# A mixture-of-experts kernel: gate-up weights of most experts in one 8 MB load

## The chip, the core and the metric

The kernel runs on one core of a Trainium2 chip. Its engines are TensorE (PE: matrix products into PSUM), VectorE (DVE), ScalarE (ACT), GpSimd (POOL) and SyncE (SP). Here SyncE only waits for events and issues the DMAs that bring weights from the chip's memory (HBM) into SBUF; a core's DMAs run on 16 DMA engines. The metric is the device time of one execution in microseconds. MB and KB of loads are binary (a load of 4 MB has 4,194,304 bytes); GB/s are decimal.

## What is computed

One transformer block of 256 tokens with width 1024, in float32: two attention branches (a latent one and a sparse one), their gated sum as a residual, then a mixture of 32 experts, of which each token takes the best 4, and a last RMSNorm. The part that matters here is the mixture. For each expert e, with its tokens xb gathered:

```python
h = xb @ w_gate_up[e] + b_gate_up[e]
gate = jnp.minimum(h[:, :D_EXPERT], SWIGLU_LIMIT)
lin = jnp.clip(h[:, D_EXPERT:], -SWIGLU_LIMIT, SWIGLU_LIMIT)
glu = gate * jax.nn.sigmoid(SWIGLU_ALPHA * gate)
return ((lin + 1.0) * glu) @ w_down[e] + b_down[e]
```

w_gate_up[e] is 1024 x 2048 (8 MB) and w_down[e] is 1024 x 1024 (4 MB). All 32 experts are computed, so 384 MB of expert weights have to come from HBM.

## The kernel before

The first 327 us are the attention and the routing; during them the weights of the first expert and a half are already loaded. Then the 32 experts follow one another, 64 token slots each. For every expert TensorE runs: the gate-up product (`gate_up`, 64 matmuls in four steps of 16, one for each 2 MB of weights), then `until_act_turned` (gather of the next expert's tokens, scatter of the previous expert's result, some transposes), then the down product (`down`, twice 16 matmuls, 2 MB of weights each). In the profile the gate-up matmuls are those of L1220 and the down matmuls those of L1245.

Weights live in a ring of ten places of 2 MB in SBUF (`places`, 20 MB of it; `place_at(n)` gives the place of load number n). An expert is six numbers: n = 6e to 6e+3 are the four quarters of gate-up, 6e+4 and 6e+5 the two halves of down. (Load 5 and load 16 go to an eleventh place that is used twice only, in w_sum_mem.) A place becomes free when TensorE has used what is in it. TensorE signals that with semaphores, one for each step of the expert: `USED` = [load_used0, load_used1, load_used2, h_done, load_used4, y_ps]. A wait for USED[3] at i means that i experts are through with their gate-up product, and a wait for USED[5] at i that i experts are through with their down product. A load into a place n needs the use of n - 10, so the gate-up weights of expert e lie on places that held quarters 2 and 3 and the down halves of expert e - 2.

SyncE issues all weight loads in one order, expert by expert, gate-up ahead of down, and stands at each wait until it is met. There are three kinds of load before the change:

- experts 0 to 4: single loads of 2 MB (`item_load`, L513). A gate-up quarter then has rows of 16 KB, one for each of the 128 partitions.
- experts 5 to 29, in a hardware loop of five experts (five rounds): three double loads of 4 MB (`double_load`, L545), two for gate-up and one for down. A double load fills two neighbouring places, and its 128 rows are 32 KB long. The first gate-up load of expert i waits for USED[3] at i - 1 (expert i - 2 through with gate-up), the second for USED[5] at i - 1 (expert i - 2 done), the down load for USED[1] at i (expert i - 1 through with two quarters).
- experts 30 and 31 by a list written out: gate-up of both in double loads, then the four halves of down in single loads, the last one split into two of 1 MB (`half_of_down`, L519).

TensorE waits for a double load once, at the first of its two steps. At the end it takes the two last experts together (`two_last_items`): gate-up 30, gate-up 31, then the down products.

In HBM, gate-up weights have rows of 8 KB (2048 numbers), and the view `gu_v` gives partition p four neighbouring rows for each half h: 32 KB in one piece, with 32 KB from one partition to the next.

Of the kernel before, what the change touches and what calls it, by code (L numbers as in the profile page):

```python
# [20 lines left out]
N_EXPERTS = 32  # L21
# [4 lines left out]
P = 128  # L26
# [23 lines left out]
RING = 6  # L50
# [24 lines left out]
def hybrid_block_kernel(nc, x, x_turned, w_in, lora_gain_turned, w_uq, w_ukv, w_o_mla, w_o_dsa,  # L75
# [10 lines left out]
    out_v = out.rearrange("b (t p) d -> p (b t) d", p=P)  # L86
    wr_v = w_router.rearrange("a (k p) n -> p (a k) n", p=P)

    gu_v = w_gate_up.rearrange("a e (h p k) n -> (a e) h p k n", h=2, k=4)
    dn_v = w_down.rearrange("e p (h k n) -> e h p k n", h=2, k=4)  # L90
    bdn_v = b_down.rearrange("a e n -> (a e) n")

# [18 lines left out]

    LOADS, PLACES, PERIOD = 6, 10, 5
    GU_LOADS = 4
    FIRST_DOUBLE, BEFORE_LAST = 5, N_EXPERTS - 2
    TAIL = LOADS * BEFORE_LAST
    freed = [UNIT[u][0] for u in ("oa1", "oa0", "ob1", "ob0", "wo1", "wo0")]
    LAST_FRONT = {UNIT[u][0]: READER[u] for u in ("oa1", "oa0", "ob1", "ob0", "wo1", "wo0")}
    EARLY, GATES, QUERIES, LATE = RING, RING + 1, RING + 2, RING + 3
# [40 lines left out]
    with ExitStack() as ctx:  # L159
# [254 lines left out]
        def place_at(n):  # L414

            if n in (LOADS - 1, LOADS + PLACES):
                return ONCE
            return ORDER[(n - (n >= LOADS) - (n > LOADS + PLACES)) % PLACES]

        def landed_at(n, again=0):  # L420

            s = place_at(n)
            uses = sum(place_at(o) == s for o in range(n + 1))
            return s, (loaded[s] if s < RING else 0) + 16 * uses + 16 * (LOADS * PERIOD // PLACES) * again

        def second_landed(n):

            s = place_at(n)
            singles = sum(place_at(o) == s for o in range(LOADS * FIRST_DOUBLE))
            return s, (loaded[s] if s < RING else 0) + 16 * (singles + 1)  # L430

        def over_extra(eng, prepare, item, n_extra, finish=lambda: None):

# [42 lines left out]
        def _(sp):  # L476
# [38 lines left out]
            def half_of_down(n, half, done):  # L515

                rows = place[place_at(n)].rearrange("p (k n) -> p k n", k=4)[:, 2 * half:2 * half + 2, :]
                src = dn_v[n // LOADS:n // LOADS + 1, 1, :, 2 * half:2 * half + 2, :].rearrange("e p k n -> p (e k) n")
                sp.dma_start(rows, src).then_inc(done, 16)  # L519
# [27 lines left out]

            def double_item(i, n, e):

                sp.wait_ge(USED[3], i - 1)  # L550
                double_load(place_at(n), 0, e)
                sp.wait_ge(USED[5], i - 1)
                double_load(place_at(n + 2), 2, e)
                sp.wait_ge(USED[1], i)
                double_load(place_at(n + 4), 4, e)

            second = LOADS + PLACES - 5
            sp.wait_ge(first_half_used, 1)
# [1 line left out]
            sp.wait_ge(USED[0], 1)  # L560
            half_of_down(second, 1, second_half_loaded)
            for n in range(second + 1, LOADS * FIRST_DOUBLE):
                i, j = divmod(n - (PLACES + 1 if n <= LOADS + 2 * PLACES else PLACES), LOADS)
                sp.wait_ge(USED[j], i + 1)
                item_load(place_at(n), n % LOADS, slice(n // LOADS, n // LOADS + 1))
            with sp.Fori(0, (BEFORE_LAST - FIRST_DOUBLE) // PERIOD) as m:
                for k in range(PERIOD):
                    i = m * PERIOD + (k + FIRST_DOUBLE)
                    double_item(i, LOADS * (k + FIRST_DOUBLE), bass.ds(m * PERIOD + (k + FIRST_DOUBLE), 1))


            def tail_place(n):
                return place_at(TAIL + n)

            def tail_load(n, j, e):
                item_load(tail_place(n), j, slice(e, e + 1))

            e = BEFORE_LAST
            sp.wait_ge(USED[3], e - 1)
            double_load(tail_place(0), 0, slice(e, e + 1))  # L580
            sp.wait_ge(USED[5], e - 1)
            double_load(tail_place(2), 2, slice(e, e + 1))
            sp.wait_ge(USED[1], e)
            double_load(tail_place(4), 0, slice(e + 1, e + 2))
            sp.wait_ge(USED[3], e)
            double_load(tail_place(6), 2, slice(e + 1, e + 2))
            sp.wait_ge(USED[4], e)
            tail_load(8, 4, e)
            sp.wait_ge(USED[5], e)
            tail_load(9, 5, e)  # L590
            sp.wait_ge(USED[0], e + 1)
            tail_load(10, 4, e + 1)
            sp.wait_ge(USED[1], e + 1)
            half_of_down(TAIL + 11, 0, place_loaded[tail_place(11)])
            half_of_down(TAIL + 11, 1, last_half_loaded)

            def extra(g, k, q):
# [277 lines left out]
        def _(pe):  # L875
# [387 lines left out]
                act_turned(i, BY)  # L1263
                turn_rows(i + 1)

            def item(i, at, again=0, extra=False, double=False):

                if extra:
                    bias(i)

                def landed(j):
                    s, value = landed_at(at + j, again)
                    if not (double and j % 2):
                        pe.wait_ge(place_loaded[s], value)
                    if at + j == 2 * LOADS - 1:
                        pe.wait_ge(second_half_loaded, 16)
                    return place[s]

                gate_up(i, landed, first=(at == 0))
                until_act_turned(i, extra)  # L1280
                pe.wait_ge(actT_sb, i + 1)
                for h in range(2):
                    down(landed(GU_LOADS + h), h)

            def two_last_items():

                def landed(n, second=False):
                    s, value = second_landed(TAIL + n) if second else landed_at(TAIL + n)
                    pe.wait_ge(place_loaded[s], value)
                    return place[s]  # L1290

                def of_pair(n):
                    return place[place_at(TAIL + n)] if n % 2 else landed(n)

                a, b = BEFORE_LAST, N_EXPERTS - 1
                gate_up(a, lambda j: of_pair(j))
                until_act_turned(a)
                gate_up(b, lambda j: of_pair(GU_LOADS + j))
                pe.wait_ge(actT_sb, a + 1)
                down(landed(8), 0)  # L1300
                act_turned(b, BM)
                down(landed(9, second=True), 1)
                pe.wait_ge(actT_sb, b + 1)
                down(landed(10), 0, BG, ACT_T_LAST)
                scatter_previous(b)
                gates_out(b)
                w = landed(11, second=True)
                down_rows(w, 1, range(0, 2), BG, ACT_T_LAST)
                pe.wait_ge(last_half_loaded, 16)
                down_rows(w, 1, range(2, 4), BG, ACT_T_LAST).then_inc(y_ps, 1)  # L1310

            for i in range(FIRST_DOUBLE):
                item(i, LOADS * i)
            with pe.Fori(0, (BEFORE_LAST - FIRST_DOUBLE) // PERIOD) as m:
                for k in range(PERIOD):
                    item(m * PERIOD + (k + FIRST_DOUBLE), LOADS * (k + FIRST_DOUBLE), again=m, double=True)
            n_extra = load_n_extra(pe)
            two_last_items()

# [12 lines left out]

            with pe.If(n_extra < 1):
                last_scatter(0)
            over_extra_by_period(pe, prepare, lambda g, k, q: item(q + N_EXPERTS, LOADS * (N_EXPERTS + k), g, extra=True, double=True), n_extra,
                                 lambda: last_scatter(n_extra))


# [657 lines left out]
def laid_out(np, inputs):  # L1996

    a = {name: np.asarray(v) for name, v in inputs.items()}
    w_in, uq = by_rows(a["w_in"][0]).copy(), by_rows(a["w_uq"][0]).reshape(P, Q_LORA // P, HEADS, MLA_QK)
    a["x_turned"] = np.concatenate([a["norm_attn_g"][0].reshape(KD, P).T, by_rows(a["x"][0].T).reshape(P, -1)], 1)  # L2000
    a["lora_gain_turned"] = np.concatenate([a[n][0].reshape(-1, P).T for n in ("q_lora_g", "kv_lora_g")], 1)
    a["ffn_gain_turned"] = a["norm_ffn_g"][0].reshape(KD, P).T
    pairs = w_in[:, :, C_QKV:C_QKV + 2 * HEADS * HD].reshape(P, KD, HEADS, 2, 2, HD // 2)
    w_in[:, :, C_QKV:C_QKV + 2 * HEADS * HD] = pairs.transpose(0, 1, 2, 4, 3, 5).reshape(P, KD, -1)
    a["w_in"] = np.concatenate([w_in[:, :, c:c + w].reshape(P, -1) for _, c, w in IN_UNITS], 1)
    a["w_uq"] = np.concatenate([uq[..., 0:HD].reshape(P, -1), uq[..., HD:].reshape(P, -1)], 1)
    a["w_ukv"] = np.concatenate([by_rows(a[n][0]).reshape(P, -1) for n in ("w_uk", "w_uv")], 1)
    for n in ("w_o_mla", "w_o_dsa", "w_out"):
        w = by_rows(a[n][0])
        a[n] = np.concatenate([w[:, :, c * COLS:(c + 1) * COLS].reshape(P, -1) for c in range(2)], 1)  # L2010
    a["w_down"] = a["w_down"][0].reshape(N_EXPERTS, 2, P, 4 * D_MODEL).transpose(0, 2, 1, 3).reshape(N_EXPERTS, P, -1)
    a["b_gate_up"] = a["b_gate_up"][0].reshape(N_EXPERTS, 2, 2, COLS).transpose(1, 0, 2, 3).reshape(P, COLS)
    return a

# [25 lines left out]
```

## Time and profile before

| | us |
|---|---|
| median of 3 runs | 1239.38 |
| lowest and highest run | 1236.62, 1239.89 |
| the profiled execution | 1239.57 |
| its span, first to last instruction | 1237.7 |
| TensorE busy | 1197.5 (97% of the span) |
| weight queue (q1), share of 16 DMA engines' span | 85.6% |
| mean clock granted to TensorE, share of full | 0.989 |

The profile is one execution of the program. Its page gives busy time of each engine, the span in 40 slices of 30.9 us, and the chain of work that ended last: from the last instruction back, at each step to whatever released it. A chain that goes through "DMA places<-in_w_gate_up" had to wait for such a load at that time. Times are counted from the first instruction. Matmuls are pipelined, so TensorE's busy share says little; its waits say more.

### The profile page before, as it was taken

What the parts mean: (1) busy time and instruction counts of PE and PEld (TensorE: products, weight loads), DVE (VectorE), ACT (ScalarE), POOL (GpSimd) and SP (SyncE); (2) the same over time, 40 slices, a digit from 0 to 9 for tenths busy, and PEclk for the clock granted to TensorE, in tenths of its full rate; (3) what the DMA queues carried; (4) which work ended last, traced back from release to release, by engine and by line L of the source; (5) the groups of instructions that cost most, each with busy time, mean ns of one, the idle gap of its engine ahead of it and who ended that gap; (6) DMA issues with size and microseconds to landing.
All of it is one profiled execution on the core that took longest, in us unless ns stands there. A gap on an engine that the chain in (4) does not pass through costs nothing.

```text
span 1237.7 us, 12987 instructions
## 1 busy us (share of the span) xinstructions
PE 1197.5 (97%) x5278; PEld 515.9 (42%) x5278; DVE 343.9 (28%) x747; ACT 214.1 (17%) x385; POOL 1.8 (0%) x8
## 2 busy tenths in 40 slices
PE   9999999999999999999999989999999999999987
PEld 6778655444433333333333333333333333333332
DVE  2347677877421111112111111111111111111112
ACT  3230222201311111111111111111111111111102
POOL 0000000000000000000000000000000000000000
PEclk9999999999999999999999999999999999999999
DMA  9824232368899999999999999999999999999993
GB/s 378 344 111 181 100 152 112 141 259 339 332 410 431 432 410 435 428 433 431 431 433 431 432 432 431 432 432 430 433 430 433 431 433 431 433 430 434 428 428 162
DMA packets 24929, 453.19 MB, mean 366 GB/s; under 512 B 4096, under 2 KB 4480, under 8 KB 7616
## 3 DMA queue, kind: packets, MB, share of 16 engines
q1 hardware_dynamic: 21744, 448.74, 85.6%
q10 hardware_dynamic: 3152, 3.99, 1.0%
q8 instruction: 24, 0.39, 0.1%
q14 instruction: 9, 0.07, 0.0%
HBM read 451.67 MB, written 1.05 MB: 366 GB/s over the span
## 4 chain that ended last, share of the span: by engine, by line
PE 71%; DMA 27%; DVE 1%; ACT 0%; issue 0%; DVEq 0%; SPq 0%; ACTq 0%
DMA places<-in_w_gate_up 27%; PE bank L1220 21%; PE bank L1245 13%; PE bank L1031 11%; PE bank L896 7%; PE bank L1180 4%; PE bank L1161 3%; PE bank L1189 2%; PE bank L931 2%; PE bank L1172 1%; PE bank L908 1%; PE bank L890 1%; PE bank L1237 1%; PE bank L1152 1%; PE bank L1080 1%; PE bank L1065 0%
## 5 line engine op out<-in xcount | busy, mean ns | idle before, releaser
L1220 PE MATMUL bank<-places,mem_lt 128*64 128x512 f32 x2048 | 460.4, 606 | 25.2 <-DMA places<-in_w_gate_up 24.1
L1220 PEld LDWEIGHTS bank<-places,mem_lt 128*64 128x64 f32 x2048 | 148.0, 139 | 331.2 <-issue 288.8
L1245 PE MATMUL bank<-places,roped 128*64 128x512 f32 x960 | 213.0, 595 | 0.0
L1894 DVE TENSOR_SCALAR places<-bank 128x512 f32<-128x512 f32 x32 | 22.1, 692 | 682.1 <-PE bank L1220 682.1
L1245 PEld LDWEIGHTS bank<-places,roped 128*64 128x64 f32 x960 | 66.2, 137 | 123.6 <-issue 120.0
L818 ACT ACTIVATE roped<-places 128x512 f32<-128x512 f32 x32 | 20.2, 630 | 445.9 <-DVE places L1894 445.9
L1180 PE MATMUL bank<-rot_b,misc 64*128 64x512 f32 x264 | 65.6, 615 | 0.7 <-ACT rot_b L828 0.7
L1031 PE MATMUL bank<-places 128*128 128x512 f32 x144 | 64.2, 594 | 0.7 <-ACT places L642 0.7
L1161 PE MATMUL bank<-mem_v,misc 128*64 128x512 f32 x256 | 60.4, 592 | 0.0
L896 PE MATMUL bank<-places 128*128 128x256 f32 x256 | 55.5, 379 | 0.0
L828 ACT ACTIVATE rot_b<-bank 128x512 f32<-128x512 f32 x32 | 19.1, 598 | 203.1 <-PE bank L1245 203.1
L896 PEld LDWEIGHTS bank<-places 128*128 128x128 f32 x256 | 48.6, 190 | 6.9 <-issue 0.3
L1180 PEld LDWEIGHTS bank<-rot_b,misc 64*128 64x128 f32 x264 | 22.7, 186 | 43.1 <-issue 41.5
L1031 PEld LDWEIGHTS bank<-places 128*128 128x128 f32 x144 | 26.6, 190 | 31.0 <-issue 30.0
L818 ACT ACT_TABLE_LOAD x30 | 38.5, 1283 | 0.5
L642 ACT ACTIVATE places<-bank 128x512 f32<-128x512 f32 (+1 forms) x41 | 21.8, 548 | 82.2 <-PE bank L890 34.0
L823 ACT ACTIVATE roped<-bank 128x512 f32<-128x512 f32 x31 | 18.5, 598 | 93.6 <-PE bank L1237 93.6
L1889 DVE COPY misc<-bank 128x256 f32<-128x256 f32 x32 | 13.6, 425 | 73.9 <-PE bank L1152 73.9
L716 ACT ACTIVATE places<-places,negmax 128x128 f32<-128x128 f32 (+1 forms) x32 | 14.3, 447 | 114.6 <-DVE negmax L1638 114.6
L1161 PEld LDWEIGHTS bank<-mem_v,misc 128*64 128x64 f32 x256 | 18.3, 137 | 36.8 <-issue 36.8
L1189 PE MATMUL bank<-roped,rot_a 64*128 64x512 f32 x128 | 32.9, 591 | 0.0
L1172 PE MATMUL bank<-cst,mem_lt 128*128 128x128 f32 x128 | 23.1, 303 | 3.9
(232 smaller groups left out, 878.1 us busy)
## 6 DMA issues: line engine op xcount, KB each, us to landing
places<-in_w_gate_up SPq DMA_DIRECT2D x54, 4096.0 KB, 37.8
places<-in_w_down SPq DMA_DIRECT2D x25, 4096.0 KB, 38.9
places<-in_w_gate_up SPq DMA_DIRECT2D x20, 2048.0 KB, 11.6
places<-in_w_in SPq DMA_DIRECT2D x10, 2048.0 KB, 7.4
places<-in_w_down SPq DMA_DIRECT2D x10, 2048.0 KB, 13.3
places<-in_w_o_mla SPq DMA_DIRECT2D x2, 2048.0 KB, 10.1
places<-in_w_o_dsa SPq DMA_DIRECT2D x2, 2048.0 KB, 9.3
places<-in_w_out SPq DMA_DIRECT2D x2, 2048.0 KB, 10.7
```

The costliest lines, as they stand in the source:

```text
L642: ins = nc.scalar.activation(dst, src, ACT.Copy)
L818: nc.scalar.activation(SG, GC, ACT.Sigmoid, scale=SWIGLU_ALPHA).then_inc(sig, 1)
L896: last = nc.tensor.matmul(o, lhs(k), rhs(k), start=(k == 0), stop=(k == kk - 1))
L931: ins = nc.tensor.matmul(bank[TILE[f"lat{c}{t}"][0]][:, 0:LATC], HT[:, k, tok(t)], w[:, c * LATC:(c + 1) * LATC], start=(k == 0), stop=(k ...
L1031: last = nc.tensor.matmul(o[:, :], lhs[:, k, :], w[:, k, :], start=(k == 0), stop=(k == 3))
L1161: last = nc.tensor.matmul(BM[SLOTS * h:SLOTS * (h + 1), :], GP[:, t, :], HN[:, t, h * COLS:(h + 1) * COLS], start=(t == 0), stop=(t == T - 1))
L1172: last = nc.tensor.transpose(BM[:, k * P:(k + 1) * P], rows[:, k, :], ident)
L1180: ins = nc.tensor.matmul(bank[2 * t + h][:, :], PGT[half, tok(t)], Y[half, :], start=False, stop=stop)
L1189: ins = nc.tensor.matmul(b[:, :], PICK[half, :], BIAS[half, :], start=True, stop=False)
L1220: ins = nc.tensor.matmul((BG, BL)[n // 2][SLOTS * (n % 2):SLOTS * (n % 2 + 1), :], lhs, w[:, a + n * COLS:a + (n + 1) * COLS], start=False ...
L1245: ins = nc.tensor.matmul(o[SLOTS * n:SLOTS * (n + 1), :], act_t[:, k, SLOTS * h:SLOTS * (h + 1)], w[:, a:a + COLS], start=(h == 0 and k == ...
L1894: nc.vector.tensor_scalar(GC, BG[:, :], SWIGLU_LIMIT, None, ALU.min).then_inc(clipped, 1)
```

## The change

The host now lays w_gate_up out so that each partition's eight rows of an expert lie together, 64 KB in one piece. Experts 6 to 28 are loaded by double_item. Where the four places of an expert's gate-up weights are neighbours (`in_one`: (6e - 2) mod 10 is at most 6, true for four experts of five: all but 10, 15, 20 and 25), they come in one load of 8 MB with 128 rows of 64 KB, which waits for USED[5] at i - 1 only. Experts 10, 15, 20 and 25 keep two gate-up loads of 4 MB. Down stays one load of 4 MB. Expert 5 and experts 29, 30 and 31 are loaded by single loads of 2 MB, each waiting for its own place (`freed_by`); the order of 30 and 31 is as before. The loop has four rounds (experts 6 to 25), and 26 to 28 are written out after it, as is TensorE's part of them and of 29. TensorE waits once for an 8 MB load, ahead of all 64 matmuls. The bytes loaded and the matmuls are the same.

```diff
-    gu_v = w_gate_up.rearrange("a e (h p k) n -> (a e) h p k n", h=2, k=4)
+    gu_v = w_gate_up.rearrange("e p (h k n) -> e h p k n", h=2, k=4)
...
-    FIRST_DOUBLE, BEFORE_LAST = 5, N_EXPERTS - 2
+    FIRST_DOUBLE, LAST_DOUBLE, BEFORE_LAST = 6, N_EXPERTS - 4, N_EXPERTS - 2
+    ROUNDS = (LAST_DOUBLE + 1 - FIRST_DOUBLE) // PERIOD
     TAIL = LOADS * BEFORE_LAST
+    TAIL_ORDER = [(BEFORE_LAST + e, j) for part in (range(0, GU_LOADS), range(GU_LOADS, LOADS))
+                  for e in range(2) for j in part]
...
+        def in_one(n):
+
+            e = n // LOADS
+            return FIRST_DOUBLE <= e <= LAST_DOUBLE and (LOADS * e - 2) % PLACES + GU_LOADS <= PLACES
+
+        def signals(n):
+
+            e, j = divmod(n, LOADS)
+            if in_one(n):
+                return j in (0, GU_LOADS)
+            return n % 2 == 0 or not (FIRST_DOUBLE <= e <= LAST_DOUBLE or e >= N_EXPERTS)
...
             def double_item(i, n, e):
 
-                sp.wait_ge(USED[3], i - 1)
-                double_load(place_at(n), 0, e)
-                sp.wait_ge(USED[5], i - 1)
-                double_load(place_at(n + 2), 2, e)
+                if in_one(n):
+                    sp.wait_ge(USED[5], i - 1)
+                    s = place_at(n)
+                    rows = places[:, home[s]:home[s] + GU_LOADS * RINGW].rearrange("p (k n) -> p k n", k=KD)
+                    sp.dma_start(rows, w_gate_up[e, :, :].rearrange("e p (k n) -> p (e k) n", k=KD))\
+                        .then_inc(place_loaded[s], 16)
+                else:
+                    sp.wait_ge(USED[3], i - 1)
+                    double_load(place_at(n), 0, e)
+                    sp.wait_ge(USED[5], i - 1)
+                    double_load(place_at(n + 2), 2, e)
                 sp.wait_ge(USED[1], i)
                 double_load(place_at(n + 4), 4, e)
...
+            for e in range(FIRST_DOUBLE + PERIOD * ROUNDS, LAST_DOUBLE + 1):
+                double_item(e, LOADS * e, slice(e, e + 1))
+            for n in range(LOADS * (LAST_DOUBLE + 1), LOADS * N_EXPERTS):
+                e, j = TAIL_ORDER[n - TAIL] if n >= TAIL else divmod(n, LOADS)
+                freed_by(n)
+                if n < LOADS * N_EXPERTS - 1:
+                    item_load(place_at(n), j, slice(e, e + 1))
+            half_of_down(TAIL + 11, 0, place_loaded[place_at(TAIL + 11)])
             half_of_down(TAIL + 11, 1, last_half_loaded)
...
                 def landed(j):
                     s, value = landed_at(at + j, again)
-                    if not (double and j % 2):
+                    if signals(at + j):
                         pe.wait_ge(place_loaded[s], value)
...
+    a["w_gate_up"] = a["w_gate_up"][0].reshape(N_EXPERTS, 2, P, -1).transpose(0, 2, 1, 3).reshape(N_EXPERTS, P, -1)
```

SyncE's queue at the entry to the loop. In a row, 128x4096 is a load of 2 MB, 128x8192 of 4 MB, 128x16384 of 8 MB; behind "waits" stand the semaphores. Before (the last two single loads of expert 4, then expert 5 and the start of 6):

```order
L513 DMA places<-in_w_down 128x4096 [waits load_used0]
L513 DMA places<-in_w_down 128x4096 [waits load_used1]
L566 UNCONDITIONAL_BRANCH
L566 ISA
L545 ISA [waits h_done]
L545 DMA places<-in_w_gate_up 128x8192
L545 ISA [waits y_ps]
L545 DMA places<-in_w_gate_up 128x8192
L545 ISA [waits load_used1]
L545 DMA places<-in_w_down 128x8192
L545 ISA [waits h_done]
L545 DMA places<-in_w_gate_up 128x8192
```

After (expert 5, then expert 6 as the first of the loop):

```order
L523 DMA places<-in_w_gate_up 128x4096 [waits load_used2]
L523 DMA places<-in_w_gate_up 128x4096 [waits h_done]
L523 DMA places<-in_w_gate_up 128x4096 [waits load_used4]
L523 DMA places<-in_w_gate_up 128x4096 [waits y_ps]
L523 DMA places<-in_w_down 128x4096 [waits load_used0]
L523 DMA places<-in_w_down 128x4096 [waits load_used1]
L587 UNCONDITIONAL_BRANCH
L587 ISA
L564 ISA [waits y_ps]
L564 DMA places<-in_w_gate_up 128x16384
L555 ISA [waits load_used1]
L555 DMA places<-in_w_down 128x8192
```

The wait for h_done ahead of a first half of gate-up is gone, and all of it stands behind the wait for y_ps; expert 5 has six waits in place of three.

SyncE's queue behind the loop. Before, experts 30 and 31:

```order
L545 DMA places<-in_w_gate_up 128x8192 [waits h_done]
L545 DMA places<-in_w_gate_up 128x8192 [waits y_ps]
L545 DMA places<-in_w_gate_up 128x8192 [waits load_used1]
L545 DMA places<-in_w_gate_up 128x8192 [waits h_done]
L513 DMA places<-in_w_down 128x4096 [waits load_used4]
```

After, the end of expert 28 and expert 29:

```order
L564 DMA places<-in_w_gate_up 128x16384 [waits y_ps]
L555 DMA places<-in_w_down 128x8192 [waits load_used1]
L523 DMA places<-in_w_gate_up 128x4096 [waits load_used2]
L523 DMA places<-in_w_gate_up 128x4096 [waits h_done]
L523 DMA places<-in_w_gate_up 128x4096 [waits load_used4]
L523 DMA places<-in_w_gate_up 128x4096 [waits y_ps]
```

Gate-up weights of the last experts now come in quarters, each behind a wait of its own.

## Rows read from the trace of the kernel before

**Rows 1.** The page: DMA's busy tenths in 40 slices, GB/s, shares of the chain.
```profile
DMA  9824232368899999999999999999999999999993
GB/s 378 344 111 181 100 152 112 141 259 339 332 410 431 432 410 435 428 433 431 431 433 431 432 432 431 432 432 430 433 430 433 431 433 431 433 430 434 428 428 162
...
PE 71%; DMA 27%; DVE 1%; ACT 0%; issue 0%; DVEq 0%; SPq 0%; ACTq 0%
```

**Rows 2.** The chain, 840 to 1240 us: start us, us, what.
```profile
888.72 7.09 PE bank L1220 x32
...
909.19 37.77 DMA places<-in_w_gate_up
947.00 8.78 PE bank L1220 x32
...
1180.77 8.54 PE bank L1220 x32
...
1196.18 13.95 PE bank L1220 x64
```

**Rows 3.** The chain, 320 to 700 us.
```profile
435.63 13.73 PE bank L1220 x64
...
462.57 13.73 PE bank L1220 x64
...
489.51 13.73 PE bank L1220 x64
...
678.28 35.51 DMA places<-in_w_gate_up
```

**Rows 4.** Timeline of SyncE's queue: start of the first, us to the last's end.
```profile
422.65 13.51 SPq L545 DMA_DIRECT2D places<-in_w_gate_up  x2
442.69 0.33 SPq L545 DMA_DIRECT2D places<-in_w_down  x1
449.56 13.52 SPq L545 DMA_DIRECT2D places<-in_w_gate_up  x2
```

**Rows 5.** Loads issued at 422.65, 435.83, 442.69 and 462.75: size, us to landing.
```profile
places<-in_w_gate_up SPq DMA_DIRECT2D x1, 4096.0 KB, 16.2
...
places<-in_w_gate_up SPq DMA_DIRECT2D x1, 4096.0 KB, 14.8
...
places<-in_w_down SPq DMA_DIRECT2D x1, 4096.0 KB, 17.6
...
places<-in_w_gate_up SPq DMA_DIRECT2D x1, 4096.0 KB, 17.0
```

**Rows 6.** DMA from 104 to 105 us: packets moved, and the load issued.
```profile
DMA packets 0, 0.00 MB, mean 0 GB/s; under 512 B 0, under 2 KB 0, under 8 KB 0
...
places<-in_w_in SPq DMA_DIRECT2D x1, 2048.0 KB, 7.2
```

**Rows 7.** Stretches: us, busy of each engine, PEclk, DMA share, GB/s (last).
```profile
370.00:430.00 60.00, 59.62 (x284) 22.45 (x284) 11.20 (x28) 10.40 (x15) 0.00 (x0) 1.00 1.01 429
470.00:670.00 200.00, 199.11 (x938) 72.36 (x934) 32.04 (x75) 31.35 (x44) 0.00 (x0) 1.00 1.00 431
...
408.00:435.00 27.00, 26.87 (x128) 9.75 (x126) 4.17 (x10) 4.30 (x6) 0.00 (x0) 1.00 1.02 435
435.00:462.00 27.00, 26.87 (x130) 9.76 (x128) 4.17 (x10) 4.30 (x6) 0.00 (x0) 1.00 0.97 405
...
1122.40:1125.60 3.20, 3.20 (x10) 0.96 (x8) 0.00 (x0) 0.00 (x0) 0.00 (x0) 0.50 1.00 430
```

**Rows 8.** TensorE's timeline: gate-up matmuls that waited, in brackets the wait.
```profile
859.57 7.09 PE L1220 MATMUL bank<-places,mem_lt 128*64 128x512 f32 x32 [1.99 <-DMA places<-in_w_gate_up]
...
1092.73 7.09 PE L1220 MATMUL bank<-places,mem_lt 128*64 128x512 f32 x32 [0.30 <-DMA places<-in_w_gate_up]
1121.88 8.78 PE L1220 MATMUL bank<-places,mem_lt 128*64 128x512 f32 x32 [1.99 <-DMA places<-in_w_gate_up]
...
1180.77 8.54 PE L1220 MATMUL bank<-places,mem_lt 128*64 128x512 f32 x32 [2.57 <-DMA places<-in_w_gate_up]
```

More of the change, by code:

```diff
@@ L418, in place_at @@
             return ORDER[(n - (n >= LOADS) - (n > LOADS + PLACES)) % PLACES]
+        def in_one(n):
[6 more added lines that the diff above has]
+            return n % 2 == 0 or not (FIRST_DOUBLE <= e <= LAST_DOUBLE or e >= N_EXPERTS)
         def landed_at(n, again=0):
             s = place_at(n)
[L423 to L430, printed above, removed]
+            uses = sum(place_at(o) == s and signals(o) for o in range(n + 1))
+            later = sum(place_at(o) == s and signals(o) for o in range(n + 1, n + 1 + LOADS * PERIOD))
+            return s, (loaded[s] if s < RING else 0) + 16 * uses + 16 * later * again
         def over_extra(eng, prepare, item, n_extra, finish=lambda: None):
@@ L548, in double_item, with freed_by @@
             def double_item(i, n, e):
-                sp.wait_ge(USED[3], i - 1)
-                double_load(place_at(n), 0, e)
-                sp.wait_ge(USED[5], i - 1)
-                double_load(place_at(n + 2), 2, e)
+                if in_one(n):
[9 more added lines that the diff above has]
+                    double_load(place_at(n + 2), 2, e)
                 sp.wait_ge(USED[1], i)
                 double_load(place_at(n + 4), 4, e)
+            def freed_by(n):
+                i, j = divmod(n - (PLACES + 1 if n <= LOADS + 2 * PLACES else PLACES), LOADS)
+                sp.wait_ge(USED[j], i + 1)
             second = LOADS + PLACES - 5
@@ L562, in _ @@
             for n in range(second + 1, LOADS * FIRST_DOUBLE):
-                i, j = divmod(n - (PLACES + 1 if n <= LOADS + 2 * PLACES else PLACES), LOADS)
-                sp.wait_ge(USED[j], i + 1)
+                freed_by(n)
                 item_load(place_at(n), n % LOADS, slice(n // LOADS, n // LOADS + 1))
-            with sp.Fori(0, (BEFORE_LAST - FIRST_DOUBLE) // PERIOD) as m:
+            with sp.Fori(0, ROUNDS) as m:
                 for k in range(PERIOD):
@@ L569, in _ @@
                     double_item(i, LOADS * (k + FIRST_DOUBLE), bass.ds(m * PERIOD + (k + FIRST_DOUBLE), 1))
[L572 to L594, printed above, removed]
+            for e in range(FIRST_DOUBLE + PERIOD * ROUNDS, LAST_DOUBLE + 1):
+                double_item(e, LOADS * e, slice(e, e + 1))
+            for n in range(LOADS * (LAST_DOUBLE + 1), LOADS * N_EXPERTS):
+                e, j = TAIL_ORDER[n - TAIL] if n >= TAIL else divmod(n, LOADS)
+                freed_by(n)
+                if n < LOADS * N_EXPERTS - 1:
+                    item_load(place_at(n), j, slice(e, e + 1))
+            half_of_down(TAIL + 11, 0, place_loaded[place_at(TAIL + 11)])
             half_of_down(TAIL + 11, 1, last_half_loaded)
@@ L1264, in until_act_turned, with item @@
                 turn_rows(i + 1)
-            def item(i, at, again=0, extra=False, double=False):
+            def item(i, at, again=0, extra=False):
                 if extra:
@@ L1285, in two_last_items, with landed @@
             def two_last_items():
-                def landed(n, second=False):
-                    s, value = second_landed(TAIL + n) if second else landed_at(TAIL + n)
+                def landed(n):
+                    s, value = landed_at(TAIL + n)
                     pe.wait_ge(place_loaded[s], value)
                     return place[s]
-                def of_pair(n):
-                    return place[place_at(TAIL + n)] if n % 2 else landed(n)
                 a, b = BEFORE_LAST, N_EXPERTS - 1
-                gate_up(a, lambda j: of_pair(j))
+                gate_up(a, lambda j: landed(j))
                 until_act_turned(a)
-                gate_up(b, lambda j: of_pair(GU_LOADS + j))
+                gate_up(b, lambda j: landed(GU_LOADS + j))
                 pe.wait_ge(actT_sb, a + 1)
@@ L1301, in two_last_items @@
                 act_turned(b, BM)
-                down(landed(9, second=True), 1)
+                down(landed(9), 1)
                 pe.wait_ge(actT_sb, b + 1)
@@ L1306, in two_last_items @@
                 gates_out(b)
-                w = landed(11, second=True)
+                w = landed(11)
                 down_rows(w, 1, range(0, 2), BG, ACT_T_LAST)
@@ L1313, in _ @@
                 item(i, LOADS * i)
-            with pe.Fori(0, (BEFORE_LAST - FIRST_DOUBLE) // PERIOD) as m:
+            with pe.Fori(0, ROUNDS) as m:
                 for k in range(PERIOD):
-                    item(m * PERIOD + (k + FIRST_DOUBLE), LOADS * (k + FIRST_DOUBLE), again=m, double=True)
+                    item(m * PERIOD + (k + FIRST_DOUBLE), LOADS * (k + FIRST_DOUBLE), again=m)
+            for i in range(FIRST_DOUBLE + PERIOD * ROUNDS, BEFORE_LAST):
+                item(i, LOADS * i)
             n_extra = load_n_extra(pe)
@@ L1334, in _ @@
                 last_scatter(0)
-            over_extra_by_period(pe, prepare, lambda g, k, q: item(q + N_EXPERTS, LOADS * (N_EXPERTS + k), g, extra=True, double=True), n_extra,
+            over_extra_by_period(pe, prepare, lambda g, k, q: item(q + N_EXPERTS, LOADS * (N_EXPERTS + k), g, extra=True), n_extra,
                                  lambda: last_scatter(n_extra))
```

## The prediction

> **What bounds the kernel now.** I read the page first: the slices of the span and the chain that ended last [rows 1]. From slice 12 on (340 us) the DMA digits stand at 9 and the rate at 410 to 435 GB/s, while TensorE is busy for 97% of the span, so either could be the bound. The chain gives TensorE 71% and the gate-up loads 27%. In order of time it splits [rows 2, 3]: from 327 us to 678 it runs through TensorE alone, one expert after another, each 26.94 us (gate-up at 435.63, 462.57, 489.51), and from 678 to 1180.8 two experts take 58.3 us (888.72 to 947.00), and the chain then stands for 35 to 38 us at a time at in_w_gate_up (37.77 at 909.19). An expert's weights are 12.58 million bytes; at the 431 to 432 GB/s of full stretches [rows 1, 7] that is 29.1 us, 9.71 for each third (4 MB, 4,194,304 bytes). So the DMA is always slower than TensorE (29.1 against 26.94); TensorE only lives on a lead for the first thirteen experts. The DMA is the bound from the first expert on, and whatever leaves it idle after 350 us comes back at the end. The last stretch is TensorE's again: the second half of expert 30's gate-up weights lands at 1180.7, and from there to the end nothing waits for a load [rows 2].
>
> **Part 1, the hole ahead of expert 6 (what is added).** Before, expert 6's gate-up weights are asked for in two 4 MB loads. SyncE issues the first at 449.56, when TensorE has finished expert 4's gate-up, and the second at 462.75 (449.56 + 13.52 - 0.33), when expert 4's second down half is used at 462.57 [rows 3, 4]. The queue at that moment is not empty: expert 5's down load, issued at 442.69, lands 17.6 us later, at 460.3; the two gate-up loads follow it, 9.7 each, the second at 479.7 (462.75 + 17.0) [rows 5], and down 6 behind them at 489.4. After the change all 8 MB wait for the later of the two events and are issued at 462.75, while all that was asked for before has landed by 460.3 or a little earlier. (Earlier, because expert 5's six single loads wait for finer events: before, there was already a small hole, for the 4 MB load issued at 435.83 landed at 450.6, 11.8 after its predecessor at 438.9, not 9.7.) So the 16 engines run dry, wait for TensorE, and start anew.
> What a start from an empty queue costs: a 2 MB load issued between 104 and 105 us, when not one packet moved, landed after 7.2 us [rows 6], where the same load in a full queue takes half of 9.7 to 9.8, 4.9. The start costs 2.3. The 8 MB then land at 462.75 + 2 x 9.71 + 2.3 = 484.5, against 479.7: +4.8. Upper bound: the small hole cost 2.1 (11.8 less 9.7) although the queue was not quite empty; if a start with longer rows costs that much more, +6.9. Lower bound: +2.4, the bare time from 460.3 to 462.75. I take +5.3, near the measured start, with some of the second. TensorE does not feel it at once: it needs these weights only at 489.51. Down 6 was issued long before the 8 MB land, and the load for expert 7, issued at 489.6, comes before down 6 lands (484.5 + 9.7 = 494.2), so there is no second hole: from there TensorE frees places every 26.94 us and the DMA wants one set every 29.1.
>
> **Part 2, longer rows (what is removed).** 256 rows of 32 KB become 128 of 64 KB in 19 experts (6 to 28 without 10, 15, 20, 25). The same doubling can be read from the trace: 16 KB rows run at 429 GB/s, 32 KB rows at 431 to 432 [rows 7], that is 9.78 against 9.71 for 4 MB, 0.07 for 128 rows fewer. A gate-up load of 64 KB rows has 128 rows fewer: 0.074 x 18 (those after the hole and up to expert 28) = 1.3, and 1.4 with expert 6's own. Bounds: 0 if each row is still moved in two pieces, 2.8 if twice as much. I take -1.4. The instructions saved on SyncE (one issue of 0.33 us per expert) cost nothing before and bring nothing: SyncE mostly waits. Beside this row stands a rule of the Trainium skill (DMA: Bandwidth & Descriptors, "Where 436 GB/s comes from"): the ports carry 435 GB/s. By it the gain of an estimate at the ceiling would be 0.7% of 18 loads of 19.4 us, 2.5, instead of 1.3.
>
> **Part 3, TensorE starts an expert only when all 8 MB are there (what is moved).** While the DMA is the bound this is hidden: TensorE needs 26.94 us for an expert and has 29.1. Its waits now stand in one piece of 2.1 us ahead of the expert. Only the last expert so loaded counts, 28. Before, the second half of its gate-up weights lands at 1121.8 (the matmuls that waited for it begin at 1121.88), experts 29 and 30 follow at the DMA's pace, and TensorE is through with gate-up 30 at 1189.3 (1180.77 + 8.54) [rows 2, 8]: 67.5 us behind that landing. After, TensorE begins gate-up 28 at its landing and goes on without a wait, since the single loads of 29 to 31 run ahead: 29's last quarter lands 29.2 us after 28's weights, and is needed at 26.94 + 10.3 = 37.2. So gate-up 30 ends 2 x 26.94 + 13.73 = 67.6 behind the landing: +0.1. The finer loads at the end, which could have saved half of 7 us of gate-up 30 behind its landing, save nothing, because TensorE is no longer waiting there. The rest of the tail (gate-up 31 at 1196.18, the down products, scatter, norm) is unchanged, and its loads land in time: ten times 4 MB behind gate-up 28 take 97 to 98 us, and the last MB is needed some 101 us behind it.
> The clock: the trace has 17 waits such as those in [rows 8]: of the eleven of 1.9 to 2.6 us seven were followed by 32 matmuls in 8.5 to 8.8 us and four by 7.09, the six of 0.3 us never slower than 7.09; the granted clock of such a pair is the lower of its two levels, 1.2 GHz, for some 3.4 us ([rows 7]: 0.50 of full speed from 1122.4 to 1125.6). One such fall costs 1.7 (8.78 against 7.09). Between experts that hides in the 2.1 us of wait (0.4 remain, and the next expert then begins unharmed), but at expert 28 it goes into the end. Expert 26 follows a long wait (25 comes in halves, so its waits gather to 4.3 us) and falls, 27 then not, 28 again likely: +1.7, with 0 as the other end.
>
> **Part 4, expert 5 and the tail in single loads.** 4 MB in 16 KB rows take 0.07 more; expert 5 that is 0.2, and lies ahead of the hole, so it is hidden. Those of 29 to 31 lie behind the landing that counts. Zero.
>
> **Sum.** 5.3 - 1.4 + 0.1 + 1.7 = +5.7 us. The profiled execution took 1239.57 (span 1237.7 and 1.9 around it), which is 0.2 over the median of the three runs, 1239.38. Forecast 1239.57 + 5.7 = 1245.3 us. With the bounds of each term: 2.4 - 2.8 + 0.1 + 0 = -0.3 to 6.9 - 0 + 0.1 + 1.7 = +8.7; the middle of the forecast's own case is 1243.1 to 1247.5.
>
> **Rivals.**
> (a) Within 0.3% (up to 1243.1; 0.3% is 3.7 us, about what a measurement of this kernel can tell from no change). The hole costs 4.8 and the clock doesn't fall at expert 28: 4.8 - 1.4 + 0.1 = +3.5, 1243.1; or the start of the 8 MB is cheaper. For it: some waits of 1.98 us left the clock alone [rows 8]. Against: the event that releases the load is fixed by TensorE. 25%.
> (b) Faster. The hole is there, but 64 KB rows run so much better that they pay for it. It decides at 5.7 + 3.7 = 9.4 us, 2.7% of 18 loads of 19.4 us, thus 443 GB/s. Against it: the best full stretch, 408 to 435 us, moved 435 [rows 7]. Just past that point the time is 1235 us. 6%.
> (c) The 64 KB rows run slower. Each percent costs 3.5 us; the slowest stretch near a full queue, 435 to 462 us, had 405 GB/s, 6% less [rows 7], which for all 18 would be 21 us: 1267. The pitch between rows in memory goes from 32 to 64 KB; 32 shows no loss, and no row shows 64. 6%. A rule of the Trainium skill bears on it (DMA: Bandwidth & Descriptors, "Latency and other measured facts"): row pitches at large powers of two slow copies down, 207 GB/s at 512 KiB against 214 with a padded pitch, about half at 4 MiB; as an estimate, the 3% of 512 KiB would be 11 us here.
> (d) TensorE becomes the bound in the last group, because the clock stays low for twice as long: an expert of 26.94 + 3.4 = 30.3 against 29.1, 1.2 for each of 26 and 27 and 1.7 more at 28: +4, 1249.5. 6%.
> The forecast itself: 57%. The edit does what it says: SyncE's row of 128 x 16384 shows it, and PE waits once for 32 matmuls.
>
> **Numbers.** 1241 to 1250 holds the forecast's case, the upper part of (a) (17%) and (d), 80%. Faster 6%, within 0.3% 25%, slower 69% (57 + 6 + 6).
>
> **What would show it.** In the profile after: the GB/s slices dip once near 456 to 466 us, down to 0 for some us; the 8 MB load of expert 6 lands about 22 us after its issue; later loads land 19.35 apart plus 9.7; TensorE's waits begin at expert 9 (about 571 us) instead of 14 and stand ahead of 64 matmuls; behind gate-up 28's landing there is no wait for a load. The prediction is wrong if the dip is missing, if gate-up loads run away from 432 GB/s by over 1%, or if TensorE waits again in experts 29 to 31.

## The result, and the profile after

The changed kernel takes 1244.32 us (median of 7 runs, 1243.82 to 1244.67) against 1239.38 (median of 7, 1236.62 to 1240.13): ratio 1.0043, 95% interval 1.0032 to 1.0053. It is slower, and clear of the 0.3%. The profiled execution took 1244.67 us with a span of 1242.7, 5.0 over the span before.

Page of the changed kernel: TensorE's clock and DMA's busy share in tenths, GB/s in 40 slices, and the shares of the chain.

```profile
PEclk9999999999999999999999999999989999999999
DMA  9834232368899989999999999999999999999994
GB/s 374 339 116 178 101 152 112 146 252 344 329 412 429 427 340 437 419 429 431 435 439 439 422 428 433 427 439 431 429 441 430 439 425 436 435 427 422 428 428 189
...
PE 76%; DMA 22%; DVE 1%; ACT 0%; issue 0%; DVEq 0%; SPq 0%; ACTq 0%
```

Slice 15 (435 to 466 us) moves 340 GB/s where [rows 1] has 410 for the same slice, and there is no other such dip after 350 us. Against the 432 GB/s of a full stretch, 92 less for 31.07 us is 2.9 million bytes, for which the DMA needs 6.6 us; the kernel before lost 22 GB/s, or 1.6 us, in that slice. (The digit 9 of the same row in slices 16 to 39 says that nothing else stopped it.) The chain now goes through TensorE for 76% and through loads for 22%.

Timeline of SyncE's queue in the changed kernel around it: start, us to the last's end, what.

```profile
419.65 16.97 SPq L523 DMA_DIRECT2D places<-in_w_gate_up  x4
439.73 3.76 SPq L523 DMA_DIRECT2D places<-in_w_down  x2
463.40 0.36 SPq L564 DMA_DIRECT2D places<-in_w_gate_up  x1
470.25 0.34 SPq L555 DMA_DIRECT2D places<-in_w_down  x1
```

This answers to [rows 4]: between 443.5 and 463.4 nothing is asked for. Stretches of the changed kernel, columns as in [rows 7]:

```profile
456.00:459.00 3.00, 3.00 (x16) 1.05 (x16) 0.39 (x3) 0.60 (x1) 0.00 (x0) 1.00 0.40 169
459.00:464.00 5.00, 5.00 (x26) 1.69 (x24) 0.00 (x0) 0.74 (x2) 0.00 (x0) 1.00 0.00 0
...
700.00:1100.00 400.00, 380.07 (x1732) 139.86 (x1730) 58.31 (x140) 60.22 (x84) 0.00 (x0) 0.97 1.00 432
```

For five whole microseconds not a byte moves, while TensorE works at full share: the engines are dry and TensorE does not notice yet. The load that ends it, issued at 463.40, in the view of DMA issues (us to landing last):

```profile
places<-in_w_gate_up SPq DMA_DIRECT2D x1, 23.1
```

It lands at 463.40 + 23.1 = 486.5, where the second half landed at 479.7 before [rows 5].

TensorE's timeline in the changed kernel, gate-up matmuls with their waits, answering to [rows 8]:

```profile
544.77 13.95 PE L1226 MATMUL bank<-places,mem_lt 128*64 128x512 f32 x64 [0.76 <-DMA places<-in_w_gate_up]
573.99 13.95 PE L1226 MATMUL bank<-places,mem_lt 128*64 128x512 f32 x64 [2.06 <-DMA places<-in_w_gate_up]
632.16 15.49 PE L1226 MATMUL bank<-places,mem_lt 128*64 128x512 f32 x64 [4.07 <-DMA places<-in_w_gate_up]
661.22 13.95 PE L1226 MATMUL bank<-places,mem_lt 128*64 128x512 f32 x64 [0.36 <-DMA places<-in_w_gate_up]
...
1126.56 13.95 PE L1226 MATMUL bank<-places,mem_lt 128*64 128x512 f32 x64 [1.90 <-DMA places<-in_w_gate_up]
```

The waits begin at expert 8 (544.77) and stand ahead of all 64 matmuls. Experts 11 and 12 begin 661.22 - 632.16 = 29.06 us apart, against 888.72 - 859.57 = 29.15 before: the longer rows. (From expert 11 to 28 the mean is (1126.56 - 632.16) / 17 = 29.08, since every fifth pair is 29.15 apart here too.) Expert 28 begins at 1126.56, and its matmuls take 13.95, so the clock did not fall there. The chain from then on:

```profile
1126.56 13.95 PE bank L1226 x64
...
1153.72 13.73 PE bank L1226 x64
...
1180.66 13.73 PE bank L1226 x64
...
1201.27 13.95 PE bank L1226 x64
```

No piece of it is a load. Gate-up 30 ends at 1180.66 + 13.73 = 1194.4; before, 1189.3 [rows 2].

### The profile page after: what moved, and what is told of

It is laid out like the page before. It is cut to its first block, busy times and chain, and to the rows that moved or that the text cites. A ratio compares the mean times of both kernels' runs of the same rounds, so it can differ in the third digit from the quotient of the medians.

```text
span 1242.7 us, 12899 instructions
## 1 busy us (share of the span) xinstructions
PE 1197.5 (96%) x5278; PEld 523.6 (42%) x5278; DVE 343.9 (28%) x747; ACT 214.1 (17%) x385; POOL 1.8 (0%) x8
## 4 chain that ended last, share of the span: by engine, by line
PE 76%; DMA 22%; DVE 1%; ACT 0%; issue 0%; DVEq 0%; SPq 0%; ACTq 0%
PE bank L1226 26%; DMA places<-in_w_gate_up 22%; PE bank L1251 13%; PE bank L1037 11%; PE bank L902 7%; PE bank L1186 4%; PE bank L1167 3%; PE bank L937 2%; PE bank L1195 2%; PE bank L1178 1%; PE bank L914 1%; PE bank L896 1%; PE bank L1243 1%; PE bank L1158 1%; PE bank L1086 1%; PE bank L1071 0%
## 5 line engine op out<-in xcount | busy, mean ns | idle before, releaser
L1226 PEld LDWEIGHTS bank<-places,mem_lt 128*64 128x64 f32 x2048 | 154.6, 139 | 329.1 <-issue 302.9
L1178 PE MATMUL bank<-cst,mem_lt 128*128 128x128 f32 x128 | 23.1, 303 | 4.0
```

The lines of the kernel that those rows point to most:

```text
L1178: last = nc.tensor.transpose(BM[:, k * P:(k + 1) * P], rows[:, k, :], ident)
L1226: ins = nc.tensor.matmul((BG, BL)[n // 2][SLOTS * (n % 2):SLOTS * (n % 2 + 1), :], lhs, w[:, a + n * COLS:a + (n + 1) * COLS], start=False ...
```

## The experiments

Two theories. A, that of the prediction: one hole ahead of expert 6, since the 8 MB load has to wait for TensorE while the queue is short; behind it 8 MB loads are harmless, but one at expert 28 makes TensorE late for the tail. B: 8 MB loads, or rows of 64 KB, cost something wherever they stand. All ratios are to the kernel before, run beside each experiment on the same chip, with 95% intervals.

### The rows alone

Edit of the changed kernel (and the host's line for w_gate_up taken out):

```diff
-    gu_v = w_gate_up.rearrange("e p (h k n) -> e h p k n", h=2, k=4)
+    gu_v = w_gate_up.rearrange("a e (h p k) n -> (a e) h p k n", h=2, k=4)
...
-                    rows = places[:, home[s]:home[s] + GU_LOADS * RINGW].rearrange("p (k n) -> p k n", k=KD)
-                    sp.dma_start(rows, w_gate_up[e, :, :].rearrange("e p (k n) -> p (e k) n", k=KD))\
+                    rows = places[:, home[s]:home[s] + GU_LOADS * RINGW].rearrange("p (h w) -> p h w", h=2)
+                    sp.dma_start(rows, gu_v[e, :, :, :, :].rearrange("e h p k n -> p (e h) (k n)"))\
```

> The changed kernel with its 8 MB loads, waits and order, but w_gate_up laid out as before, so that each 8 MB load has 256 pieces of 32 KB instead of 128 rows of 64 KB. It measures the rows' length alone. Theory A: the hole is the same, pairs of gate-up and down land 29.14 us apart instead of 29.06, and the time is 1.3 to 2 us over the changed kernel, 1245.5 to 1246.5. Rival: the length gives nothing, 1244.3.

Measured: 1245.34 us, ratio 1.0054 (1.0040 to 1.0069); the changed kernel had 1.0043, and 1.0046 when it was measured again. The times alone leave it open, for the intervals overlap. The pace in TensorE's timeline does not (three 8 MB experts in a row):

```profile
805.98 13.95 PE L1226 MATMUL bank<-places,mem_lt 128*64 128x512 f32 x64 [0.48 <-DMA places<-in_w_gate_up]
835.12 13.95 PE L1226 MATMUL bank<-places,mem_lt 128*64 128x512 f32 x64 [1.98 <-DMA places<-in_w_gate_up]
```

29.14 us apart with 256 pieces, 29.06 with 128 rows (the same two experts begin at 806.63 and 835.69 in the changed kernel): 0.08 for an expert. From expert 11 to 28 the mean is 29.15 here against 29.08. So the long rows do help, as much as 16 to 32 KB did. Their 18 to 19 experts are worth 1.4 to 1.5 us.

### Where the 8 MB loads begin

The experiments below use the changed kernel with the first and last expert of the 8 MB loads as numbers of their own, and the loop begun later so that its rounds are alike:

```diff
-            return FIRST_DOUBLE <= e <= LAST_DOUBLE and (LOADS * e - 2) % PLACES + GU_LOADS <= PLACES
+            return FIRST_ONE <= e <= LAST_ONE and (LOADS * e - 2) % PLACES + GU_LOADS <= PLACES
```

`one_from_9`: FIRST_ONE 9, LAST_ONE 28.

> One part undone: experts 6, 7 and 8 get their gate-up weights in two 4 MB loads again, the 8 MB loads begin at expert 9; all else as in the changed kernel. Theory A (the queue runs dry once, ahead of expert 6, because the 8 MB load waits for TensorE): the slices show no dip near 460 us; expert 6's gate-up lands near 478.3 instead of 486.5; rows of 64 KB for 16 experts still give back 1.5 us, and the end still hangs on the landing of gate-up 28. 1236.8 us, or 1238.5 if the clock falls at expert 28: 6 to 7.5 us under the changed kernel. Theory B (8 MB loads cost time wherever they stand): 16 of 19 are still there, so at most a sixth of the loss goes, 1243 to 1244 us.

Measured: 1240.11 us, ratio 1.0011 (1.0001 to 1.0020). Two thirds and more of the loss are gone with 3 of 19 loads, so B is out. The time is 1.6 to 3.3 over what A gave. One part of that is a small hole that is left: the first 8 MB load is issued at 543.15, only 2.4 us before the load ahead of it lands (545.6), and lands 22.9 us later, at 566.0; at the pace of the kernel without such loads (below) it would be 564.6. The other: at expert 28 the clock fell in the profiled execution.

```profile
1120.53 15.65 PE L1229 MATMUL bank<-places,mem_lt 128*64 128x512 f32 x64 [2.12 <-DMA places<-in_w_gate_up]
```

That is the 1.7 us of the prediction's fourth term, which the changed kernel did not pay. Runs from 1238.1 to 1241.6 fit an event that comes in some executions only; that is argued, not shown.

`one_from_7`: FIRST_ONE 7, LAST_ONE 28.

> One expert moved: the 8 MB loads begin at 7 instead of 6, up to 28. Theory A gives the hole by a sum: the load for expert e is issued when expert e - 2 is done (462.4 + 26.94 for each further expert), lands 3.5 + 19.35 later, and without a hole would have landed at 477.2 + 29.1 for each: 9.3 (expert 6, seen), 6.0 (expert 7), 3.8 (8), 1.3 (9, seen as 1.2). So the gate-up weights of 7 land near 512.3 and the time is some 3.2 us under the changed kernel, 1241 us. Theory B (size or rows everywhere): 1/19 of the difference, the same as the changed kernel.

Measured: 1243.20 us, ratio 1.0039 (1.0025 to 1.0053), 0.8 us under the changed kernel measured beside it (1244.00), not 3.2. The hole did what the sum says: issued at 489.02, landed 23.1 later, at 512.1 (512.3 expected). Its sum promised too much, though: it took 9.3 for the changed kernel's hole from an execution that issued the load 1.0 us later (463.40 against 462.43). Beside changed_again (the changed kernel once more, below), where expert 7's weights landed at 514.6, the move was worth 2.5 there. And expert 28 begins at 1124.65 against 1125.52, which leaves 0.9: between the two places 1.6 us were lost again, and most of it in one step. The gate-up load of expert 14, issued at 685.10, landed at 715.8 as it should; the down load behind it, issued at 694.08, landed at 726.9, some 11 us after it and not 9.7. From 722 to 724 us, while that load was arriving, the trace has a packet of the instruction queue (q8) beside the weights' own:

```profile
q1 hardware_dynamic: 36, 0.92, 108.1%
q8 instruction: 1, 0.02, 3.4%
```

Such a packet of code (16 KB) took 3.4% of 16 engines' time for 2 us, which is 1.1 us of one engine. That a load then lands late because one of its 16 engines is late is argued. The coincidence is not one of this trace alone. In the twelve traces, of the loads from 485 us on that were issued at least 3 us before their predecessor landed, 147 had a packet of code between the two landings and 730 had none. Measured against the usual distance for their size (19.35 us for 8 MB, 9.71 for 4 MB, 4.90 for 2 MB), 22 of the 147 landed 0.3 to 1.6 us late; of the 730 none was late by more than 0.12. So all landings that were 0.3 us late or more have a packet of code before them, but most packets bring no such delay, and what decides is open. This kernel has 21 such packets after 400 us, the changed one 16, the kernel before 11; no run changes the code alone.

### No 8 MB load at all, and none at the end

`no_one`: no expert is loaded in one piece; all else as changed.

> No 8 MB load at all: experts 6 to 28 in 4 MB loads (rows of 32 KB, 64 KB apart in memory), 0 to 5 and 29 to 31 in 2 MB loads. Theory A: 1236.0 us, 1.2 over one_9_to_24, because 13 experts lose 0.09 us each of longer rows. Theory B, or long rows that slow the DMA: faster than one_9_to_24. If the wider pitch in memory (64 instead of 32 KB) mattered, it would show as loads further apart than 9.71 us per 4 MB.

Measured: 1235.65 us, ratio 0.9975 (0.9966 to 0.9984), and measured again 1236.06, ratio 0.9977 (0.9967 to 0.9987). Expert 6's second gate-up load, issued at 462.22, took 15.0 us and landed at 477.2, 9.3 before the changed kernel's 486.5. Not all of the 9.3 is the hole. The last load of expert 5 (issued at 443.16 in the changed kernel, at 441.99 here):

```profile
places<-in_w_down SPq DMA_DIRECT2D x1, 2048.0 KB, 16.4
...
places<-in_w_down SPq DMA_DIRECT2D x1, 2048.0 KB, 15.8
```

It landed at 459.5 there and at 457.8 here, so 1.7 had been lost before it. From it to expert 6's weights it is 27.0 us in the changed kernel and 19.4 here: the hole is 7.6. In the kernel before expert 5 landed at 460.3 [rows 5], 0.8 later than in the changed one, so 6.8 of the 7.6 are seen. The pitch of 64 KB between rows costs nothing: TensorE's gate-up matmuls of two experts, one 886.24 and the next 915.40, are 29.16 apart, as before.

`one_9_to_24`: FIRST_ONE 9, LAST_ONE 24.

> As one_from_9, and experts 26 to 28 in two 4 MB gate-up loads, so that 8 MB loads stand in experts 9 to 24 only. Theory A with its third part (an 8 MB load at expert 28 makes TensorE late by a whole gate-up product, which hides what the 2 MB loads of 29 to 31 could save): TensorE is through with gate-up 30 some 4 us behind its last quarter's landing instead of 9, then the down loads bind; 1234.8 us, about 2 to 3.5 under one_from_9. Rival: the 2 MB loads at the end are worth nothing anyway, then the same as one_from_9 within 0.5 us.

Measured: 1236.06 us, ratio 0.9985 (0.9976 to 0.9995), 4.0 us under one_from_9 by the medians and 3.2 by the ratios (0.26%). The only difference is how experts 26 to 28 are loaded, and TensorE's timeline at the end of it shows why:

```profile
1121.02 7.09 PE L1229 MATMUL bank<-places,mem_lt 128*64 128x512 f32 x32 [1.83 <-DMA places<-in_w_gate_up]
1179.70 3.65 PE L1229 MATMUL bank<-places,mem_lt 128*64 128x512 f32 x16 [1.15 <-DMA places<-in_w_gate_up]
1209.07 3.65 PE L1254 MATMUL bank<-places,roped 128*64 128x512 f32 x16 [0.47 <-DMA places<-in_w_down]
1214.08 3.65 PE L1254 MATMUL bank<-places,mem_lt 128*64 128x512 f32 x16 [1.36 <-DMA places<-in_w_down]
```

Now TensorE waits for the last quarter of gate-up 30, has 16 matmuls left behind it instead of 32 or 64, and waits for two down loads as well: the end hangs on the DMA, not on the landing of expert 28. With 8 MB at 28, gate-up 30 began without a wait. From the landing of expert 28 to the end of the span it is 1234.1 - 1121.0 = 113.1 us here and 1242.7 - 1126.5 = 116.2 in the changed kernel, where no clock fell: 3.1 for the late start. That is part 3 of the prediction, shown by taking it out. (In one_from_9 it is 117.9, with 1.7 more for the fall of the clock at 28.)

`double_from_5`: as no_one, with FIRST_DOUBLE 5 (expert 5 in three 4 MB loads, as before the change).

> As no_one, but expert 5 in 4 MB loads as before the change; against the kernel before only the end differs (experts 29 to 31 in 2 MB loads). Theory A: the small hole ahead of expert 5's second gate-up load is back (a landing 11.8 behind the last one, near 450), 2 to 2.5 us over no_one; what is left against the kernel before is the worth of the finer end, 1 to 2 us: ratio 0.9990. Rival: no_one's gain is all the end's, then equal to no_one, 0.9975.

Measured: 1237.72 us, ratio 0.9992 (0.9983 to 1.0002); no_one is 2.0 us faster, as expected (0.17% by the ratios). Its second gate-up load of expert 5, issued at 435.78, took 14.7 us, as in [rows 5], and lands at 450.5. But the step of 11.8 us that was expected is not there: the load ahead of it, issued at 422.60, took 18.2 and landed at 440.8, only 9.7 before. And in the kernel before a packet of code (at 444.0) stands in the step of 11.8, so how much of its 2.1 was a hole is open. The finer end alone is worth 1 us or so, hardly to be told from nothing; the finer expert 5 is worth some 2 by the times, and expert 6's weights land at 479.6 here against 477.2 and 478.3 in the two profiles of no_one.

`one_11_to_24`: FIRST_ONE 11, LAST_ONE 24.

> 8 MB loads in experts 11 to 24 only (12 of them), the rest in 4 MB and 2 MB loads. Theory A: at expert 11 the load is issued (597.2) some 7 us before the one ahead of it lands (604.1), so the engines never run dry: no landing further than 9.8 or 19.5 behind the last one, but for the small ones of the code fetches. 1.1 us under one_9_to_24 and 0.9 (12 x 0.077) under no_one, 1235 us, ratio 0.997. Rival: an 8 MB load costs something of its own, then slower than no_one.

Measured: 1235.62 us, ratio 0.9981 (0.9972 to 0.9990). Once more, beside no_one on one chip:

> no_one once more, side by side with one_11_to_24 on one chip, since the two were measured in different company: ratio 0.9975 again. If long rows are worth what the landings show (0.077 us each), it is 0.9 us behind one_11_to_24_again.

> One question: do twelve 8 MB loads that leave no hole show in the time? Theory A: their landings are 19.35 instead of 19.43 us apart, 0.9 us under no_one_again, unless the code fetches that hit single DMA engines (up to 1.4 us each time one hits the slowest) are more in its longer program: then the same within 0.7 us.

Measured: no_one_again 1236.06, ratio 0.9977 (0.9967 to 0.9987); one_11_to_24_again 1235.93, 0.9978 (0.9969 to 0.9986). They are the same. The 8 MB loads without a hole cost nothing, and their 0.9 us is not seen in the time. The traces say where it may have gone: from 485 us on the loads with a packet of code in them landed 3.1 us late in all in one_11_to_24_again and 2.5 in one_11_to_24, against 1.5 in either profile of no_one. That fits in four executions; no run tests it by itself. Both beat both kernels: some 3 us under the kernel before, 8 under the changed one.

### The changed kernel once more

> The changed kernel again, beside the three above. Theory A: ratio to the kernel before 1.004 again; expert 6's 8 MB land 22.9 to 23.2 us after their issue (a start from the dry queue costs 3.5 to 3.8, not 2.3). Whether TensorE's clock falls at expert 28 is open: if it does, the 64 matmuls there take 15.6 us instead of 13.95 and the execution is 1.7 longer than the first profile's, 1246.3 instead of 1244.6.

Measured: 1244.00 us, ratio 1.0046 (1.0032 to 1.0059). Expert 6's load, issued at 462.43, took 23.1 us again, so it landed at 485.5. At expert 28:

```profile
1125.52 13.96 PE L1229 MATMUL bank<-places,mem_lt 128*64 128x512 f32 x64 [1.89 <-DMA places<-in_w_gate_up]
```

At expert 28 the clock did not fall in either profile of the changed kernel, nor in pieces_32k's, after waits of 1.7 to 1.9; it fell after 2.12 in one_from_9. In all twelve traces together, from 500 us on, of 24 waits of 1.89 to 1.92 us none was followed by a fall, of 60 waits of 1.94 to 2.12 us 32 were. The wait of 1.90 stands where two 8 MB experts begin 29.06 us apart, the wait of 1.99 where they begin 29.15 apart.

## Why the prediction was right, and where it was off

The forecast was +5.7 us to 1245.3; the two profiled executions are 5.1 apart, the ratio gives 5.3, and the time 1244.32 lies in the range. The direction, the place and the mechanism hold. The terms, one by one:

- **The hole (forecast +5.3, measured +6.8).** The step "the start costs 2.3" is mis-sized. A load of 19.35 us landed 23.1 after its issue, so a start costs 3.8; in five profiles it was 22.9 to 23.1, in a sixth, with 32 KB pieces, 23.0. The 2 MB load of [rows 6] was too kind a neighbour. With 2.3 the sum gave 4.8, and the forecast added 0.5. To the 6.8 the start added 1.4, and 0.65 came from expert 4, which ended later in this execution (the issue at 463.40 instead of 462.75; in changed_again 462.43, and the term is 5.8). The upper bound of 6.9 just held, with luck: it was built on the step of 11.8 us, which has a packet of code in it. "There is no second hole" was right: the next load was issued at 490.33, and the slices show none.
- **The longer rows (forecast -1.4).** 0.08 to 0.09 per expert measured in the pace, thus 1.4 to 1.5. From expert 6's landing (486.5) to 28's (1126.5) the changed kernel takes 640.0, the kernel before 642.1 (479.7 to 1121.8): 2.1 less. The other 0.6 is not the rows': the kernel before lost 0.9 in one step there (the gate-up load issued at 530.38 landed 10.6 behind its predecessor, with a packet of code between), and the changed kernel had no step so large.
- **TensorE starts late at 28 (forecast +0.1).** Gate-up 30 ends 1194.4 - 1126.5 = 67.9 behind the landing, before 67.5: +0.4. The 67.5 hold a fall of the clock, for the last 32 matmuls of gate-up 30 took 8.54 there and not 7.09 [rows 8]; without it the term would be +1.8. The claim that the 2 MB loads of the tail save nothing behind an 8 MB load at 28 is shown by one_9_to_24.
- **The clock (forecast +1.7, measured 0).** The step "28 again likely" was wrong for this kernel: the wait there was 1.9 us, not 2.1, and 64 matmuls took 13.95. The trace of before had seven falls in eleven such waits, which made it a likely guess and no more. What the prediction did not join is that its own part 2 shortens this wait: with the long rows expert 28 comes 29.06 us after 27, and after waits of 1.89 to 1.92 us no trace has a fall. That longer rows spared the clock by this is argued from the counts.
- **Expert 5 (forecast 0 for its slower rows).** Right, but the term left out that expert 5 lands earlier with finer loads; it was mentioned and not priced. It landed at 459.5 instead of 460.3 in this execution, 0.8, and at 457.6 in changed_again; this lies inside the hole's own term.

Sum as measured: 6.8 - 2.1 + 0.4 + 0 = +5.1. Two errors, 1.5 too little for the hole (0.9 of it the start, 0.65 the later issue) and 1.7 too much for the clock, nearly cancel. So the number is better than its parts, and that it came so close is luck.

Rival (a), within 0.3%, had the clock right and missed by the hole: 4.8 - 1.4 + 0.1 would have been it. (b) and (c) fall with the rates: 432 GB/s from 700 to 1100 us, and an 8 MB load takes 0.08 us of 19.4 less, 0.4%, not 2.7% less or 6% more. (d) did not come: the wait ahead of 28 shows that TensorE was not behind. The 8 MB load of expert 6 landed 23.1 us after its issue and not 22. Of what else the prediction said would show it, the waits began at expert 8 instead of 9, since the hole was longer.

## What to carry to other kernels

Where a DMA queue is the bound, look at how much is queued when a load is issued, at the one moment where the lead is smallest. Here that is not the steady state but the load for expert 6, issued when TensorE ends expert 4: the queue then holds nothing more, while later the DMA, at 29.1 us an expert, falls behind TensorE's 26.94, and loads queue up. A coarser load waits for the last of its places; what it costs is the time from the last landing to its issue plus the start, and what it brings (0.08 us an expert) has to pay for that. The same kind of load five experts later (one_11_to_24) costs nothing. And at the end of a chain, a coarse load makes the consumer late by a whole product, which hides any finer loads behind it.

## What the runs showed of the hardware

- An 8 MB load into an empty queue lands 23.0 to 23.1 us after its issue (four profiles), 3.6 to 3.8 more than its 19.35 to 19.43 in a full one; a 2 MB load costs 2.3 more [rows 6]. Issued 2.1 to 2.4 us before its predecessor landed, it took 22.9 all the same (one_from_9, one_9_to_24) and lost 1.1 to 1.5; issued 5.9 us ahead (expert 7 in the changed kernel), it lost nothing. The trace of the changed kernel moves nothing from 459 to 464 us, though the issue is at 463.40.
- Rows of 64 KB instead of 32 KB save 0.08 us in 29.14 per expert, about what 32 instead of 16 KB saved in 4 MB. A pitch of 64 KB between rows of 32 KB costs nothing at 432 GB/s (no_one).
- Every load in a full queue that landed more than 0.3 us late (22 of 877, up to 1.6) had a packet of the instruction queue between its predecessor's landing and its own.
- After 32 of 60 waits of 1.94 to 2.12 us TensorE's granted clock fell to 1.2 GHz, after none of 24 waits of 1.89 to 1.92. A fall cost 1.7 us (15.65 against 13.95 for 64 matmuls), so it lasted some 3.4. In the changed kernel (columns as in [rows 7]) it fell behind the wait of 4.07 us at 632:

```profile
632.20:635.20 3.00, 3.00 (x8) 0.97 (x10) 0.00 (x0) 0.00 (x0) 0.00 (x0) 0.50 1.12 481
```
